# Full 128 by 128 turns for the inverse's XT, and sums folded into an eviction, in an RWKV-7 stage

### What is the reference?

```python
def step(S, inp):
    r_t, w_t, k_t, v_t, a_t, b_t = inp
    sa = jnp.einsum('bhvk,bhk->bhv', S, a_t)
    S = S * w_t[:, :, None, :] + sa[..., None] * b_t[:, :, None, :] + v_t[..., None] * k_t[:, :, None, :]
    return S, jnp.einsum('bhvk,bhk->bhv', S, r_t)
...
y = ((y - mu) * lax.rsqrt(var + GN_EPS)).reshape(B, T, W) * lnx_w + lnx_b
```

### What was edited?

X and XT become separate tiles. Each level of the inverse makes X alone; XT follows by four full 128 by 128 transposes of the copied X into bank 2 and a copy. (At the last level XT is made directly, as before.) The turns of a, v, b, k, of the first X and of the normed output become full 128 by 128 transposes too. VectorE evicts G and Q instead of ScalarE and adds the identity to G and r to Q in the same operations, so the product of the identity with Z goes. Bank 2 being taken, the two LoRA products of a unit share bank 3 and run one after the other. The log decay moves from VectorE to ScalarE, the first XT is masked in one full-width operation and moved by four ScalarE copies, and the lists of all engines are reordered. The diff, cut to its core:

```diff
-                if v < NL - 1:
-                    xA.inc(act.activation(XX[:, u % 2].rearrange("p s x c k -> p (s x c k)"), both(0), ACT.Copy))
-                else:
-                    xA.inc(act.activation(XX[:, u % 2, :, 0], pair(0, 0), ACT.Copy))
+                xA.inc(act.activation(turn((X if v < NL - 1 else XT)[:, u % 2]), pair(0, 256), ACT.Copy))
+            def xt_out(u, v):
+                tT.wait(act, u, v + 1)
+                tA.inc(act.activation(flat(XT[:, u % 2]), bank[2], ACT.Copy))
...
-            def gq_out(t):
-                gT.wait(act, t)
-                gA.inc(act.activation(GQ.rearrange("p j c k -> p (j c k)"), both(4), ACT.Copy))
...
+            def xt_first_moved(n):
+                x0D.wait(act, n)
+                for h in range(2):
+                    for j in range(2):
+                        i_ = act.activation(XT[hs(h), n % 2, :, j, :], X1[hs(j), 4 * h:4 * h + 4, :], ACT.Copy)
+                x0C.inc(i_)
...
-            ld_v.inc(dve.tensor_scalar(prep_of(m).tw[:, :, :], prep_of(m).tw[:, :, :], 1.0, -0.5 * DECAY, ALU.add, ALU.mult))
+            ld_a.inc(act.activation(prep_of(m).tw[:, :, :], prep_of(m).tw[:, :, :], ACT.Identity, bias=ldc[:, 0:1], scale=-0.5 * DECAY))
...
-            def x_first(n):
-                for h in range(2):
-                    for j in range(2):
-                        i_ = dve.tensor_tensor(XX[hs(h), n % 2, h ^ j, 0], BS[hs(j), n % 3, 4 * h:4 * h + 4, 2, :], mX1[hs(j), :]..., ALU.mult)
+            def xt_first(n):
+                x0D.inc(dve.tensor_tensor(X1, BS[:, n % 3, :, 2, :], mX1[:, :].unsqueeze(1).to_broadcast([P, 8, CH]), ALU.mult))
...
-            def q_plus_r(t):
-                gA.wait(dve, t)
-                qrV.inc(dve.tensor_tensor(GQ[..., CH:P], GQ[..., CH:P], q4(RA[t // 2 % 3][:, :, 0, w]), ALU.add))
+            def gq_out(t):
+                gT.wait(dve, t)
+                for j in range(2):
+                    dve.tensor_tensor(GQ[:, j, :, 0:CH], gq[:, j, :, 0:CH], eye2[:, :].unsqueeze(1).to_broadcast([P, 4, CH]), ALU.add)
+                gV.inc(dve.tensor_tensor(GQ[..., CH:P], gq[..., CH:P], q4(RA[t // 2 % 3][:, :, 0, w]), ALU.add))
...
-        def loras_made(pe, m):
-            for c in range(2):
-                for a in range(2):
-                    mm = pe.matmul(b2(2 + a)[:, c, :], lwp[hs(a), m % 2 * 2 + c, :], lin[hs(a), :], start=True, stop=True)
+                if main(s + 3):
+                    lora_made(pe, s + 3, 0)
...
             def x_made(u, v):
                 yV.wait(pe, u, v + 1)
-                if v < NL - 1:
-                    for c, h, j in units:
-                        pe.matmul(b8(a)[hs(j), 4 + c, :], XX[hs(a), ..., 0, c, :], Yp[hs(a), 4 * j + c, :], start=True, stop=True)
+                if v:
+                    tA.wait(pe, u, v)
                 for c, h, j in units:
-                    mm = pe.matmul(b8(a)[hs(turn(v + 1, h, j)), c, :], Yp[hs(a), 4 * j + c, :], XX[hs(a), ..., 0, c, :], start=True, stop=True)
+                    if v < NL - 1:
+                        mm = pe.matmul(b8(h)[hs(j), 4 + c, :], XT[hs(h), u % 2, c, j, :], Yp[hs(h), 4 * j + c, :], start=True, stop=True)
+                    else:
+                        mm = pe.matmul(b8(h)[hs(across(h, j)), 4 + c, :], Yp[hs(h), 4 * j + c, :], XT[hs(h), u % 2, c, j, :], start=True, stop=True)
...
+            def turned(src, n, made):
+                for c in range(4):
+                    mm = pe.transpose(b4(2)[:, c, :], src[:, n % 2, c, :, :].rearrange("p h k -> p (h k)"), ident[:, :])
+                made.inc(mm)
+            def xt_turned(u, v):
+                xA.wait(pe, u, v + 1)
+                turned(X, u, tT)
...
+            def both_turned(n, first, second, made):
+                for g, src in ((6, first), (7, second)):
+                    for c in range(4):
+                        mm = pe.transpose(b4(g)[:, c, :], src[:, c, n % 2 * P:n % 2 * P + P], ident[:, :])
...
-                for k in range(2):
-                    for c in range(4):
-                        for h in range(2):
-                            mm = pe.matmul(..., GQ[hs(h), j, c, 0:CH] if k else ident[hs(h), hs(h)], Z[hs(h), i % 3, c, :], start=False, stop=(k == 1), ...)
+                for c in range(4):
+                    for h in range(2):
+                        mm = pe.matmul(..., GQ[hs(h), j, c, 0:CH], Z[hs(h), i % 3, c, :], start=False, stop=True, ...)
```

More of the change, by code:

```diff
@@ L299, in build @@
         both = lambda g: psum[:, g:g + 2, :].rearrange("p h k -> p (h k)")
+        heads = lambda g: bank[g].rearrange("p (c h k) -> p h c k", c=4, h=2)
+        turn = lambda v: v.rearrange("p c h k -> p h c k")
+        flat = lambda v: v.rearrange("p c h k -> p (c h k)")
         duo = lambda v: v.rearrange("p (h c) k -> p h c k", h=2)
@@ L349, in rwkv_sync @@
                     load_gate(s - 1)
[L350 to L353, removed]
+                if s % 2 and later(s + 5):
+                    load_lora(sp, l, (s + 5) // 2)
+                if main(s + 5) and s + 5 > LED:
+                    load_raw(sp, l, s + 5)
                 if s == NU - 1:
@@ L478, in rwkv_scalar @@
                 if unit(s):
-                    x_out(s, 0)
+                    x_first_out(s)
+                if s % 2 == 0 and later(s + 4):
+                    lora_copy(act, (s + 4) // 2)
+                if unit(s):
+                    mv_out(s)
+                if main(s + 3):
+                    mixes(act, s + 3)
                 if unit(s - 1):
                     wu_out(s - 1)
+                if unit(s):
+                    x_out(s, 0)
+                if main(s + 3):
+                    rate_w(act, s + 3)
+                if unit(s):
+                    xt_out(s, 0)
+                if unit(s - 2):
+                    post_squares(s - 2)
+                if main(s + 3):
+                    log_decay(act, s + 3)
+                if unit(s):
+                    x_out(s, 1)
                 if main(s + 3):
@@ L484, in rwkv_scalar @@
                 if unit(s - 2):
[L485 to L491, removed]
+                    gate_tanh(s - 2)
                 if main(s + 3):
@@ L494, in rwkv_scalar @@
                 if unit(s):
[L495 to L505, removed]
+                    xt_out(s, 1)
                 if main(s + 3):
@@ L508, in rwkv_scalar @@
                 if unit(s):
[L509 to L513, removed]
+                    x_out(s, 2)
+                if unit(s + 1):
+                    av_out(s + 1)
+                if unit(s):
+                    xt_out(s, 2)
+                if main(s + 3):
+                    blend(act, s + 3)
+                if unit(s + 1):
+                    xt_first_moved(s + 1)
+                if unit(s):
+                    x_out(s, 3)
                 if s % 2 == 0 and later(s + 4):
@@ L516, in rwkv_scalar @@
                 if unit(s + 1):
-                    x_first_out(s + 1)
-                if main(s + 4):
-                    mixes(act, s + 4)
+                    bk_out(s + 1)
+                if unit(s):
+                    xt_out(s, 3)
+                if unit(s - 2):
+                    scaled(s - 2)
+                if unit(s):
+                    x_out(s, 4)
         def mixed(dve, m, j):
@@ L654, in normed @@
                 yn_v.inc(dve.tensor_tensor(ych, ych, wide(st(3)), ALU.mult))
-            def q_plus_r(t):
-                gA.wait(dve, t)
+            def gq_out(t):
+                gT.wait(dve, t)
+                gq = psum[:, 4:6, :].rearrange("p j (c k) -> p j c k", c=4)
                 w = slice(t % 2 * P, t % 2 * P + P)
-                qrV.inc(dve.tensor_tensor(GQ[:, :, :, CH:P].rearrange("p j c t -> p c j t"), GQ[:, :, :, CH:P].rearrange("p j c t -> p c j t"), q4(RA[t // 2 % 3][:, :, 0, w]), ALU.add))
+                for j in range(2):
+                    dve.tensor_tensor(GQ[:, j, :, 0:CH], gq[:, j, :, 0:CH], eye2[:, :].unsqueeze(1).to_broadcast([P, 4, CH]), ALU.add)
+                gV.inc(dve.tensor_tensor(GQ[:, :, :, CH:P].rearrange("p j c t -> p c j t"), gq[:, :, :, CH:P].rearrange("p j c t -> p c j t"), q4(RA[t // 2 % 3][:, :, 0, w]), ALU.add))
             def z_new(t, j):
@@ L667, in rwkv_vector @@
             for s in SLOTS:
+                if main(s + 2):
+                    rates_k(dve, s + 2)
+                    rates_b(dve, s + 2)
+                if unit(s - 2):
+                    centred(s - 2)
                 if unit(s):
@@ L679, in rwkv_vector @@
                     masked(s, 1)
+                if main(s + 3):
+                    mixed(dve, s + 3, 1)
+                if unit(s - 2):
+                    variance(s - 2)
                 if unit(s + 1):
@@ L682, in rwkv_vector @@
                 if main(s + 3):
[L683 to L686, removed]
+                    scanned(dve, s + 3)
                 if unit(s):
                     masked(s, 2)
+                if unit(s - 1):
+                    gq_out(s - 1)
```

(151 more changed lines are left out.)

110 lines of the change are left out of this document (54 added, 56 removed).

### What did one profiled run look like?

One profiled execution on the slowest core, in us unless ns is written; L12 is line 12 of the kernel. 1 busy time (PEld: TensorE's weight loads), 2 busy tenths in 40 slices (PEclk: granted clock), 3 DMA queues, 4 the chain that ended last, 5 costly groups with the idle time before them and its releaser, 6 DMA issues. The chain is left out here.

```text
span 4402.0 us, 117089 instructions
## 1 busy us (share of the span) xinstructions
PE 3913.9 (89%) x50930; PEld 3402.4 (77%) x50930; DVE 2028.5 (46%) x4435; ACT 1542.5 (35%) x3123; POOL 739.2 (17%) x474
## 2 busy tenths in 40 slices
PE   7999999888868888879989999998888588888798
PEld 7999999777755565558989999997777455655588
DVE  6111112677735555655241111136777355565465
ACT  3000001566635665552110000015665365665421
POOL 5222221022120000002032222210212200000111
PEclk9999999999988999989989999999999799999899
DMA  3111112111114454344321111121111243543532
GB/s 142 65 71 73 73 73 79 46 54 44 43 53 136 130 172 128 106 141 147 113 83 73 73 69 72 63 83 54 44 54 35 82 154 92 174 144 109 175 124 86
DMA packets 227859, 410.70 MB, mean 93 GB/s; under 512 B 32786, under 2 KB 136980, under 8 KB 214292
## 3 DMA queue, kind: packets, MB, share of 16 engines
q1 hardware_dynamic: 213236, 320.15, 23.0%
q10 hardware_dynamic: 14112, 83.07, 4.7%
HBM read 296.39 MB, written 106.76 MB: 92 GB/s over the span
## 5 line engine op out<-in xcount | busy, mean ns | idle before, releaser
L2332 PE MATMUL psum<-x_hi,w_parts 128*128 128x416 f32 x2640 | 933.2, 354 | 43.6 <-POOL w_parts L2212 18.4
L2335 PE MATMUL psum<-x_hi,w_parts 128*128 128x416 f32 x2640 | 934.9, 354 | 0.0
L2334 PE MATMUL psum<-x_lo,w_parts 128*128 128x416 f32 x2624 | 918.5, 350 | 0.0
L2228 DVE TENSOR_TENSOR arena<-psum,arena 128x416 f32<-128x416 f32 x330 | 195.1, 593 | 1194.7 <-PE psum L2335 1190.4
L2332 PEld LDWEIGHTS psum<-x_hi,w_parts 128*128 128x128 f32 x2640 | 498.2, 189 | 54.0 <-POOL w_parts L2212 20.7
L2334 PEld LDWEIGHTS psum<-x_lo,w_parts 128*128 128x128 f32 x2624 | 494.9, 189 | 8.9 <-issue 0.6
L2335 PEld LDWEIGHTS psum<-x_hi,w_parts 128*128 128x128 f32 x2640 | 497.4, 188 | 3.4
L1405 DVE TENSOR_SCALAR_CACHE_REDUCE arena<-psum 128x512 f32<-128x512 f32 (+3 forms) x640 | 357.5, 607 | 298.9 <-PE psum L1497 161.8
L371 ACT ACTIVATE arena<-arena 128x256 f32<-128x256 f32 x16 | 8.2, 515 | 1329.2 <-POOL arena L2216 1329.2
L1525 PE MATMUL psum<-arena 128*128 128x128 f32 x2176 | 309.8, 284 | 63.9 <-ACT arena L1318 46.7
L1497 PE MATMUL psum<-arena 64*128 64x512 f32 (+3 forms) x1280 | 323.3, 609 | 46.0 <-SPq L108 23.6
(11 more groups left out here) (348 smaller groups left out, 6431.2 us busy)
## 6 DMA issues: line engine op xcount, KB each, us to landing
arena<-in_cache_k SPq DMA_DIRECT2D x256, 256.0 KB, 2.8
arena<-in_cache_v SPq DMA_DIRECT2D x256, 256.0 KB, 3.0
out_proj_t<-arena ACTq DMA_DIRECT2D x60, 1040.5 KB, 4.1
arena<-in_w_in SPq DMA_DIRECT2D x66, 512.0 KB, 3.5
arena<-out_proj_t SPq DMA_DIRECT2D x96, 257.0 KB, 3.5
arena<-out_proj_t SPq DMA_DIRECT2D x24, 1024.0 KB, 6.0
x_res<-in_x SPq DMA_DIRECT2D x10, 1664.0 KB, 12.6
m_raw<-mixed_t SPq DMA_DIRECT2D x8, 1664.0 KB, 10.5
```

The costliest lines, as they stand in the source:

```text
L2228: dve.tensor_tensor(ost[:, b % 2, 1 + g * TG:1 + (g + 1) * TG], bank[PB[q % 7]][:, 0:TG], RSTD[:, cols(g)], ALU.mult).then_inc(p_ev, 1)
L2332: pe.matmul(bank[PB[q % n]][:, 0:TG], w_hi[:, b % 3, k, :], x_hi[:, g, k, :], start=(k == 0), stop=False)
L2334: pe.matmul(bank[PB[q % n]][:, 0:TG], w_hi[:, b % 3, k, :], xl, start=False, stop=False)
L2335: mm = pe.matmul(bank[PB[q % n]][:, 0:TG], w_lo[:, b % 3, k, :], x_hi[:, g, k, :], start=False, stop=(k == KT - 1))
```

### How long did it take before?

| what | before |
|---|---|
| device time, median of 3 | 4379.33 us |
| the profiled execution, its own time | 4403.81 us |
| its span in the profile | 4402.0 us |
| mean granted TensorE clock | 0.951 |
| TensorE matmul busy | 3913.9 us, 89%, 50930 instructions |
| VectorE busy | 2028.5 us, 46%, 4435 instructions |
| ScalarE busy | 1542.5 us, 35%, 3123 instructions |
| RWKV stage, first layer | about 817 to 1306 us of the span |
| RWKV stage, second layer | about 2975 to 3480 us of the span |

### What was expected?

TensorE was taken to bound the RWKV units: -1.6 us array work, about -1 issue waits, +0.5 waits on VectorE, so -2.1 us a unit, times 32: -67 us, to 4312 us, range 4255 to 4362.

### Faster or slower?

The kernel now needs 2.5% less time.

| what | before | after |
|---|---|---|
| device time, median of 4 | 4378.27 us | 4269.69 us |
| ratio | | 0.975, 95% interval 0.9733 to 0.9767 |
| the profiled execution, its own time and span | 4403.81, 4402.0 us | 4263.7, 4261.8 us |
| TensorE matmul busy, records | 3913.9 us, 50930 | 3878.1 us, 43634 |
| VectorE busy | 2028.5 us | 2009.6 us |

A stage is taken from the first product of Y to the first score product of the attention stage: before, 816.9 to 1318.5 and 3005.5 to 3502.9 us of the span (the times in the table of before were rougher). The median fell by 108.6 us.

A forecast was written before the change was run, and what follows sets the result against it.

The forecast's parts named there:

- TensorE sets the pace of a unit, and waits mostly on issue: RWKV stage, units of about 29.4 us: TensorE busy 27.0 us, waiting mostly on issue, some 45 us over fourteen units.
- Array work falls by 1.6 us a unit: TensorE in each RWKV unit: sum of the priced products and turns at full clock, -1.6 us.
- a group of four full turns: Transposes making XT in the inverse: 0.44 us a group after overlap, four groups adding 1.76 us a unit.
- The price of the LoRA products: LoRA products of a unit, run apart and not in pairs: from 1.14 to up to 2.1 us, +0.95.
- The saving on the turns of a, v, b and k: a and v turns, 2.25 us, become eight full ones, 0.88: -1.37 us a unit; b and k about zero.
- The identity product: Product of identity with Z, dropped: 0.47 us, twice per unit, so -0.94 us.
- About 1 us a unit of issue waits comes back: TensorE's dense small products: of roughly 3 us of issue waits a unit, about 1 us recovered.
- Waits on VectorE take back 0.5 us a unit: RWKV unit at 27 us: VectorE 85% busy, so some gain turns into waits on it, 0.5 us.
- VectorE's busy time: Per RWKV unit, stays near 23 us: eviction of G and Q adds 0.8, log decay and half-width operations take 1.4 away.
- ScalarE's: ScalarE's busy time per RWKV unit: rises by about 2 us.
- The strongest way to the other side, two more links a level showing as waits: Turn and copy before each level's product: 0.5 us showing per level costs 64 us; about 4395 us; slower given 0.09.

### Why the forecast held, and where its terms missed

**The outcome and its cause.** The kernel went from 4378.3 to 4269.7 us, 108.6 us less; forecast were 67 less (4312, range 4255 to 4362). The main cause is that TensorE hardly waits for its instructions any more. In the two RWKV stages, 128 us shorter in the profiles, its waits for "issue" (for nothing that the profile shows) fell from 102.4 to 18.7 us, its busy time by 26.6 us and its other idle time by 17.7, as full 128 by 128 turns and the dropped products took MATMUL records from 30676 to 23492. That these waits are for instructions is read from their distances: in the kernel before all 39 between 850 and 1180 us are 126 to 128 MATMUL records (with their weight loads some 256 instructions) or two, three or four times that. The effect was tested from both sides. The kernel before, each group of 16 small XT products replaced by one wide product and nothing reordered (it does not compute the inverse), ran 45.8 us faster, with issue waits at 50.3 us, at the same busy time of TensorE. In the kernel after, 64 small products a unit put back cost 25.2 us more than four wide ones, though TensorE was busy 9 us less with them.

That the time lies within the range is in part luck. Of the 67 us forecast, 51 were array work that, at equal clock, did not fall at all. The issue waits, forecast at 32 us less, gave 84 in the profiles, and the higher clock, which was not forecast, some 35 of busy time: the misses went opposite ways.

**TensorE sets the pace of a unit, and waits mostly on issue: right.** TensorE was busy 26.4 of 30.2 us before and 25.6 of 26.1 after, as means of ten units, and of the 3.8 us not busy before 3.5 were waits on issue. With the identity product put back alone the kernel took 23.7 us more, so array time still counts.

**Array work falls by 1.6 us a unit: wrong.** Busy time fell by 0.87 us a unit, and even that leans on the clock, granted at 0.96 before and 1.00 after in those ten units. In 30.2 us at a mean of 0.96 at most 1.2 us are lost to the low clock, so at equal clock the array work fell by little or nothing; over both stages, each busy stretch weighted by its granted clock, it was 772 us before and 781 after. Two terms failed. The outputs of the tokens were taken as unchanged; but with head and chunk both kept in their place in the result, only the two diagonal quarters of the array are used, and the 64 records went from 1.15 to 2.08 us. After (start us, us, then the group):

```profile
1016.21 2.08 PE L963 MATMUL psum<-arena 64*64 64x64 f32 x64
1018.25 0.70 PE L875 MATMUL psum<-arena 64*64 64x64 f32 x32
```

That was to be seen in the diff. And a group of four full turns was priced at 0.44 us and took 0.5 to 0.6 from start to start. The price of the LoRA products, now run apart, was nearly right: 0.95 us forecast, 1.12 measured. The saving on the turns of a, v, b and k was forecast at 1.37 us and measured at 1.1 as busy time. The identity product, forecast at 0.94 us, was worth 0.74 (23.7 us over 32 units).

**About 1 us a unit of issue waits comes back: the right mechanism, a third of its size.** It was 3.0 us a unit (34.6 to 4.9 us in ten units). The forecast took a third of the waits off for nearly a quarter of the records and gave no working for it; they are not in proportion. Two waits one block of 256 instructions apart lie mostly 3.7 to 4.0 us apart, which reads as if TensorE waits only where it would run through a block in less than that. So taking nearly a quarter of the records out of a dense list removed most of the waits, and a cut in a sparser list removes less: 120 records a unit, exchanged for wide products, were worth 45.8 us in the kernel before and 25.2 in the kernel after.

**The clock was in no term.** Its two levels are 1.2 and 2.4 GHz. In twenty units of the kernel before it fell nine times, each time 2.4 to 4.4 us after an issue wait began, though most of the 70 waits there were not followed by a fall; in the kernel after it stayed at 1.00 through the steady part. Over both stages the part lost at the low level, (1 - clock) times the length, is at most 65 us before and 24 after. That the waits bring the clock down is argued from this order in time; no run isolated what the clock alone is worth.

**Waits on VectorE take back 0.5 us a unit: did not come.** In ten units TensorE waited 1.8 us on VectorE before and none after. VectorE's busy time fell by 0.75 us a unit (forecast 0.6); ScalarE's rose by 2.6 (forecast about 2).

**The strongest way to the other side, two more links a level showing as waits: did not come.** In the ten units TensorE waited 0.2 us in all on ScalarE's copies of X and XT, and 0.6 on another copy of its. The list has other work between each turn and its product.

**What stays open.** The new order of the lists was not tried alone. It can explain little of the issue waits, as kernels of either order with 32 to 33 records per us of busy time wait 35 and 50 us, but that difference of 15 us may be its own. That the waits are for instruction blocks is read from their distance of 128 records and from the packets of the instruction queue, 16.4 KB each; no run changed the supply itself. The run with wide products in the kernel before also worked on other values, and what these do to the clock was not tried. Stretches with heavy data transfers were not told apart from quiet ones.

### What carries over to other kernels?

Where a profile shows TensorE waiting for "issue" in the midst of a group of small products, count the records between two such waits; if it is a constant block or a multiple of it, the price of an instruction is to be paid beside its array time, and fewer, wider ones (one full transpose for four quarter products) gain even at equal array time. Below some density the gain is nearly spent: here, at 27 to 30 MATMUL records per us of busy time, 4 to 20 us of issue waits were left in two stages of some 900, against 102 us at 37.6. And when a change moves which rows and columns of the array a small product uses, count the quarters that work at once before and after.

### What did the runs show of the hardware that was not expected?

Falls of the clock followed waits for instructions. The kernel before, in stretches of 2 us (window, us; busy time of TensorE, its weight loads, VectorE, ScalarE, GpSimd; clock, DMA share, GB/s):

```profile
1062.00:1064.00 2.00, 1.14 (x42) 1.14 (x41) 0.50 (x1) 0.72 (x1) 0.00 (x0) 1.00 0.00 0
1064.00:1066.00 2.00, 2.00 (x26) 1.41 (x21) 1.02 (x2) 0.82 (x2) 1.01 (x2) 0.87 0.04 8
1066.00:1068.00 2.00, 2.00 (x50) 1.76 (x50) 0.00 (x0) 1.07 (x3) 1.04 (x1) 0.50 0.00 0
...
1070.00:1072.00 2.00, 2.00 (x64) 1.88 (x58) 1.96 (x6) 0.58 (x1) 0.00 (x0) 0.50 0.63 152
1072.00:1074.00 2.00, 2.00 (x68) 1.71 (x68) 0.82 (x2) 2.00 (x5) 0.00 (x0) 0.92 0.89 275
```

An issue wait left TensorE busy for 1.14 of 2 us, and about 3 us later the clock was granted at half, 1.2 GHz, for some 7 us in which TensorE was busy all the time; then it rose again. Two other issue waits, at 1043 to 1044.6 and at 1047 to 1047.9 us, with 1.08 and 0.97 us busy in their stretches of 2 us, were not followed by a fall.

Small products in all four quarters of the array at once ran at 1.8 times the rate of the same products in two quarters: in the kernel after, 64 records took 2.08 us, and 1.16 with nothing changed but the half of the result's partitions to which the products of the outputs are written. The Trainium skill, page "TensorE: Matmul & The Clock Gate", section "Part 3: Packing small matmuls — row/col tiling", says that products in tiles with different rows and columns of the array run at the same time; the trace agrees.

The same VectorE instruction on the same sizes took another time once it was moved. The product that makes the scaled b, before and then after, ten times each:

```profile
L586 DVE SCALAR_TENSOR_TENSOR arena<-arena 128x512 f32<-128x512 f32 x10 | 6.8, 682 | 0.0
```

```profile
L617 DVE SCALAR_TENSOR_TENSOR arena<-arena 128x512 f32<-128x512 f32 x10 | 14.9, 1491 | 0.0
```

The trace shows what it runs beside. After, the first of the ten, with no GpSimd work beside it, took 0.68 us, and the other nine 1.58 each, all beside the same two GpSimd products (start us, us, then the instruction):

```profile
887.39 1.56 POOL L778 TENSOR_TENSOR arena<-arena 128x512 f32<-128x512 f32 x1 [11.13 <-ACT arena L492]
887.91 1.58 DVE L617 SCALAR_TENSOR_TENSOR arena<-arena 128x512 f32<-128x512 f32 x1
889.10 1.35 POOL L761 TENSOR_TENSOR arena<-arena 128x512 f32<-128x512 f32 x1
```

It does not hold for any GpSimd product: the one for the scaled k ran beside the first of these two alone, nine times of ten, and took 0.68 us each time. In the kernel before it was the products for the scaled r and k that met the second one, and took 1.22 and 1.06 us as means; after, both took 0.68. So over a unit it evened out: the three took 3.0 us before and 2.9 after.
